# Moving ten of 31 taps of a depthwise convolution from VectorE to GpSimd, and the low halves of the weights from GpSimd to VectorE

**Profiler page.** The page is one execution under the profiler, slowest core; times in us unless marked ns, Lnnn a source line. Parts: engine busy times, 40 slices in busy tenths (PEclk is TensorE's granted clock), DMA queues, the critical chain, the costliest instruction groups (busy, mean ns, idle before and its releaser), DMA issues.

```text
span 2178.6 us, 30020 instructions
## 1 busy us (share of the span) xinstructions
PE 2091.0 (96%) x9676; PEld 1691.8 (78%) x9676; DVE 1103.5 (51%) x1441; ACT 824.5 (38%) x1120; POOL 752.4 (35%) x522
## 2 busy tenths in 40 slices
PE   7999999999999999999999997999999989999997
PEld 5877788888887777788888875888887767888885
DVE  5444444444356666545454445589855443332324
ACT  5555445222244444454222243422225225422222
POOL 3111156864034333267862142444443021101012
PEclk9999999999999999999999997999999999999998
DMA  3111134443232111243533231222322222222222
GB/s 139 59 58 58 56 128 145 164 145 116 97 106 78 58 58 59 70 142 125 192 136 105 95 112 44 97 96 96 96 96 78 91 83 77 96 96 96 97 96 97
DMA packets 59663, 214.24 MB, mean 98 GB/s; under 512 B 6624, under 2 KB 6752, under 8 KB 59488
## 3 DMA queue, kind: packets, MB, share of 16 engines
q1 hardware_dynamic: 59616, 213.63, 29.2%
HBM read 211.51 MB, written 2.10 MB: 98 GB/s over the span
## 4 chain that ended last, share of the span: by engine, by line
PE 89%; DVE 3%; issue 3%; POOL 2%; ACT 2%; DMA 1%; DVEq 0%; SPq 0%; POOLq 0%; ACTq 0%
PE G L1218 27%; PE G L1220 27%; PE G L1219 27%; PE Z L1315 2%; PE O L1371 2%; PE Z L1302 1%; PE Z L1350 1%; DVE wl L616 1%; DMA raw<-stream 1%; ACT wh L336 1%; POOL ssum L1063 1%; DVE ez L731 1%; PE O L1239 0%; PE O L1245 0%; PE Z L1389 0%
## 5 line engine op out<-in xcount | busy, mean ns | idle before, releaser
L336 ACT ACTIVATE wh<-raw 128x1024 fp32r<-128x1024 f32 x348 | 369.4, 1061 | 978.5 <-PE G L1220 912.7
L1218 PE MATMUL G<-xh,wh 128*128 128x512 f32 x1648 | 655.3, 398 | 26.7 <-DVE xl L621 9.0
L1220 PE MATMUL G<-xh,wl 128*128 128x512 f32 x1648 | 646.0, 392 | 0.0
L1219 PE MATMUL G<-xl,wh 128*128 128x512 f32 x1648 | 645.6, 392 | 0.0
L616 DVE TENSOR_TENSOR wl<-raw,wh 128x1024 fp32r<-128x1024 f32 x292 | 437.0, 1496 | 216.2 <-ACT wh L336 212.6
L1218 PE MATMUL G<-yh,wh 128*128 128x512 f32 x960 | 379.4, 395 | 16.4 <-DVE wl L616 10.4
L1218 PEld LDWEIGHTS G<-xh,wh 128*128 128x128 f32 x1648 | 311.9, 189 | 104.6 <-issue 23.8
L1220 PE MATMUL G<-yh,wl 128*128 128x512 f32 x960 | 375.7, 391 | 0.0
L1219 PE MATMUL G<-yl,wh 128*128 128x512 f32 x960 | 375.7, 391 | 0.0
L1220 PEld LDWEIGHTS G<-xh,wl 128*128 128x128 f32 x1648 | 311.7, 189 | 66.8
L1219 PEld LDWEIGHTS G<-xl,wh 128*128 128x128 f32 x1648 | 312.3, 189 | 63.4 <-issue 0.7
(11 more groups left out here) (170 smaller groups left out, 1909.0 us busy)
## 6 DMA issues: line engine op xcount, KB each, us to landing
raw<-stream SPq DMA_DIRECT2D x348, 512.0 KB, 3.3
araw<-ada_w SPq DMA_DIRECT2D x48, 512.0 KB, 4.0
h<-x_t SPq DMA_DIRECT2D x8, 256.0 KB, 7.2
out_t<-h SPq DMA_DIRECT2D x8, 256.0 KB, 2.2
con<-const_d SPq DMA_DIRECT2D x1, 1536.0 KB, 10.3
vec<-vec_d SPq DMA_DIRECT2D x1, 212.0 KB, 2.5
```

Of the source, the lines that this page charges most:

```text
L336: eng.activation(wh[s][:, :, :], raw[s][:, :, :], ACT.Copy).then_inc(w_hi, 1)
L1218: eng.matmul(G[s][:, :], wh[s][:, k, :], src_h[:, k, :], start=k == 0, stop=False)
L1219: eng.matmul(G[s][:, :], wh[s][:, k, :], src_l[:, k, :], start=False, stop=False)
L1220: mm = eng.matmul(G[s][:, :], wl[s][:, k, :], src_h[:, k, :], start=False, stop=k == kt - 1)
```

**Starting point.**

- median of 3 runs: 2181.97 us (2180.67 to 2186.32)
- the profiled execution: 2180.67 us, span of the trace 2178.6 us
- TensorE busy over the span: 2091.0 us, 96%
- VectorE, ScalarE, GpSimd busy: 51%, 38%, 35%
- stretch of the change: about 1338 to 1640 us
- in 1348 to 1635 us (287 us): TensorE 287.0, VectorE 212.3, ScalarE 90.0, GpSimd 127.4 us busy

**Reference program.**

```python
proj = jnp.einsum('bsd,de->bse', h, w_in[l])
b_s, c_s, v_s, v_c, gl_c, gate_br = jnp.split(proj, SPLITS[:-1], axis=-1)

y_a = b_s * causal_dwconv(c_s * v_s, conv_short_w[l])      # 3 taps
y_a = jnp.einsum('bsc,cd->bsd', y_a, w_short_out[l])

u = v_c * jax.nn.sigmoid(gl_c)
u = causal_dwconv(u, conv_conf_w[l]) + conv_conf_b[l]      # CONF_K = 31 taps
u = jax.nn.silu(layer_norm(u, conf_ln_g[l], conf_ln_b[l]))
y_b = jnp.einsum('bsc,cd->bsd', u, w_conf_out[l])
g_a, g_b = jnp.split(jax.nn.sigmoid(gate_br), 2, axis=-1)
mix = jnp.einsum('bsd,de->bse', g_a * y_a + g_b * y_b, w_o[l])
```

**Patch.** VectorE keeps taps 0 to 20 of each tile (`ND = 21`). Its two sums now lie in SBUF, in `acc[t]` and `rstd`, instead of PSUM. GpSimd computes taps 21 to 30 in `taps(t)` with plain `tensor_tensor` instructions: a multiplication by a weight that is broadcast along the row, into `tmp[0]` or `tmp[1]`, and an addition of `tmp[1]` to `tmp[0]`, which makes 10 multiplications and 9 additions for a tile. `conv_end` on VectorE adds its own two sums, waits for GpSimd's sum and adds it with the bias. GpSimd adds the finished tile to `ssum` (`add_u`), and starts its taps of the next tile only then. The 56 `split_lo` instructions of the stretch go to VectorE, placed before the evacuation of the product or behind it. The 3-tap convolution keeps its sum in `sq[1]` (SBUF) instead of Z[2].

```diff
-NV_OPS = CONF_K + 2
+ND = 21
+NV_OPS = ND + 1
+NP_OPS = 2 * (CONF_K - ND) - 1
...
-            chain = Z
             def taps(t, part, parts):
-                for k in range(-(-CONF_K * part // parts), -(-CONF_K * (part + 1) // parts)):
-                    total = chain[k % 2][:, :]
+                for k in range(-(-ND * part // parts), -(-ND * (part + 1) // parts)):
+                    total = tile(acc, t) if k % 2 == 0 else rstd[:, :]
                     weight = col(vec, CONF_K * t + V_CW + k)
                     window = tile(cin[:, :, k:k + SEQ], t)
+                    if k == 1:
+                        wait(eng, tap_d, NV_OPS * t)
                     if k < 2:
-                        wait(eng, tap_d, NV_OPS * t)
                         eng.tensor_scalar(total, window, weight, None, ALU.mult).then_inc(tap_d, 1)
                     else:
                         eng.wait_ge(tap_d, NV_OPS * t + k - 1)
-                        eng.scalar_tensor_tensor(tile(acc, t) if k == CONF_K - 2 else total, window, weight, total,
-                                                 ALU.mult, ALU.add).then_inc(tap_d, 1)
+                        eng.scalar_tensor_tensor(total, window, weight, total, ALU.mult, ALU.add).then_inc(tap_d, 1)

             def conv_end(t):
-                eng.wait_ge(tap_d, NV_OPS * t + CONF_K)
-                eng.scalar_tensor_tensor(tile(acc, t), chain[0][:, :], col(vec, V_CB + t), tile(acc, t), ALU.add,
-                                         ALU.add).then_inc(tap_d, 1)
-                eng.wait_ge(tap_d, NV_OPS * t + CONF_K + 1)
-                eng.tensor_tensor(ssum[:, :], ssum[:, :], tile(acc, t), ALU.add).then_inc(tap_d, 1)
+                eng.wait_ge(tap_d, NV_OPS * t + ND)
+                eng.tensor_tensor(tile(acc, t), tile(acc, t), rstd[:, :], ALU.add).then_inc(tap_d, 1)
+                eng.wait_ge(tap_p, NP_OPS * t + NP_OPS)
+                eng.wait_ge(tap_d, NV_OPS * t + NV_OPS)
+                eng.scalar_tensor_tensor(tile(acc, t), tile(acc, t), col(vec, V_CB + t), tmp[0][:, :], ALU.add,
+                                         ALU.add).then_inc(u_ready, 1)
...
# VectorE, the loops over CONF (u, s = 0 and 1), SHORT (each step) and GA:
+                    split_lo(u + 1, 0)
                     eng.wait_ge(used, 2 * u + 2)
                     eng.wait_ge(evac[0], u + 1)
                     eng.tensor_tensor(tile(cin[:, :, PADC:], n), G[1][:, :], sgt[:, :], ALU.mult).then_inc(evac[1], 1)
+                    split_lo(u + 1, 1)
...
# the 3-tap convolution
-                            eng.tensor_scalar(Z[2][:, :], cv[:, 0:SEQ], weight, None, ALU.mult).then_inc(s_tap, 1)
+                            eng.tensor_scalar(sq[1][:, :], cv[:, 0:SEQ], weight, None, ALU.mult).then_inc(s_tap, 1)
...
-                            eng.scalar_tensor_tensor((Z[2] if k == 1 else sq[1])[:, :], cv[:, k:k + SEQ], weight,
-                                                     Z[2][:, :], ALU.mult, ALU.add).then_inc(s_tap, 1)
+                            eng.scalar_tensor_tensor(sq[1][:, :], cv[:, k:k + SEQ], weight, sq[1][:, :], ALU.mult,
+                                                     ALU.add).then_inc(s_tap, 1)
...
# GpSimd
-            def split_lo(u, s):
-                eng.wait_ge(w_hi, 2 * u + s + 1)
-                eng.wait_ge(w_lo, 2 * u + s)
-                eng.tensor_tensor(wl[s][:, :, :], raw[s][:, :, :], f32(wh[s][:, :, :]), ALU.subtract).then_inc(w_lo, 1)
+            def taps(t):
+                for k in range(ND, CONF_K):
+                    m = k - ND
+                    src = tile(cin[:, :, k:k + SEQ], t)
+                    weight = col(vec, CONF_K * t + V_CW + k).to_broadcast([P, SEQ])
+                    if m == 0:
+                        wait(eng, u_ready, t)
+                        eng.tensor_tensor(tmp[0][:, :], src, weight, ALU.mult).then_inc(tap_p, 1)
+                    else:
+                        before = NP_OPS * t + 2 * m - 1
+                        eng.wait_ge(tap_p, before)
+                        eng.tensor_tensor(tmp[1][:, :], src, weight, ALU.mult).then_inc(tap_p, 1)
+                        eng.wait_ge(tap_p, before + 1)
+                        eng.tensor_tensor(tmp[0][:, :], tmp[0][:, :], tmp[1][:, :], ALU.add).then_inc(tap_p, 1)
+            def add_u(t):
+                eng.wait_ge(u_ready, t + 1)
+                wait(eng, u_added, t)
+                eng.tensor_tensor(ssum[:, :], ssum[:, :], tile(acc, t), ALU.add).then_inc(u_added, 1)
...
-            with eng.Fori(U_CONF + 1, U_GB + 1) as u:
-                for s in range(2):
-                    split_lo(u, s)
+            def conv(t):
+                eng.wait_ge(evac[1], U_CONF + t + 1)
+                taps(t)
+                add_u(t)
+            loop(eng, 0, KD, conv, peel=True)
...
# TensorE, ahead of the mean
-            eng.wait_ge(tap_d, NV_OPS * KD)
+            eng.wait_ge(u_added, KD)
```

More of the change, by code:

```diff
@@ L243, in build_program @@
         padded = sem("padded")
-        tap_d = sem("tap_d")
+        tap_d, tap_p = sem("tap_d"), sem("tap_p")
+        u_ready, u_added = sem("u_ready"), sem("u_added")
         s_tap = sem("s_tap")
@@ L952, in short @@
                     u, s = step(0)
+                    split_lo(u + 1, s)
                     taps(t, 3 * par, 6)
@@ L998, in _ @@
             eng.wait_ge(var_ready, S_MEAN + 1)
+            eng.wait_ge(u_ready, KD)
             for n in range(KD):
```

**Predicted.** TensorE was taken to bound the kernel, with VectorE becoming the bound in SHORT. The terms 65 + 8 + 15 - 1 + 2 = 89 us on 2181 gave 2270 us, range 2228 to 2305.

**Effect.** The edit cost 3.6% of the run time.

The changed kernel takes 2261.29 us (median of four runs, 2258.32 to 2264.01) against 2182.87 us for the kernel before on the same chip (median of four): ratio 1.0357, 95% interval 1.0338 to 1.0377. It is slower by 3.6%. Forecast were 2270 us and a range of 2228 to 2305. The profiled execution has a span of 2257.1 us, 78.5 more than before.

The account below looks back on a forecast made before the run.

Parts of the forecast that it names:

- TensorE has nothing to gain in the stretch: CONF, SHORT and GA: TensorE is busy for the whole window, so the change can gain next to nothing.
- VectorE's own work would fit: SHORT: VectorE alone needs 31.4 us a tile after the change, against TensorE's 32.6.
- The two march in step, 1.04 us behind an addition and 0.80 behind a multiplication: SHORT: GpSimd's SBUF reads stall VectorE's instructions with two SBUF inputs, 17.5 us a tile at 95% of meetings.
- SHORT +65: SHORT stage: VectorE takes 48.9 us a tile against TensorE's 32.6, +16.3 for each of four tiles.
- CONF +8 and GA +15: CONF and GA stages: units slowed while GpSimd works, +8 us and +15 us, for two tiles each.
- The start -1: Start of the stretch: VectorE makes the first low half in 1.23 us, GpSimd needed 2.34; -1 us.
- The clock +2 in CONF and GA: CONF and GA: TensorE granted half speed after pauses, +2 us; in SHORT costed at nothing.
- The signs to look for: Mostly SHORT: TensorE busy about two thirds, taps over 1.1 us, additions 1.5 or more; half-speed matmuls would mean wrong.
- GpSimd loses: Rival: VectorE keeps GpSimd out and waits in `conv_end`, 2235 to 2270 us; chance 0.78 shared with port in turns.
- the clock gives way too: Rival: TensorE at half speed after most pauses in SHORT, +130 us there, 2330 in all; over 2305, chance 0.07.
- milder: Rival: ten stalls of 0.6 us a tile, SHORT +20, nothing elsewhere, 2188 to 2228 us; chance 0.10.
- No slower: Rival: a meeting costs under 0.06 us, VectorE fits and all is hidden, 2180 us; chance 0.05.

Follow-up runs that it names:

- e1: The changed kernel with GpSimd executing only two instructions a tile, taps 22 to 30 left out: 2182.82 us, ratio 1.0001 to the kernel before.
- e2: The changed kernel with GpSimd's 19 tap instructions a tile replaced by memsets that only write, taps 21 to 30 left out: 2182.77 us, ratio 1.0005 to before.
- e3: The changed kernel with VectorE's running sums back in PSUM, nothing left out: 2185.51 us, ratio 1.0015 to the kernel before.
- e8: The kernel of e3 with ND = 19, so that GpSimd has 12 taps, nothing left out: 2207.94 us, ratio 1.0112 to the kernel before.

**Why the prediction was right.**

- **TensorE has nothing to gain in the stretch.** Right. e1 and e2, in which VectorE and GpSimd keep up (e1 leaves taps 22 to 30 out, e2 taps 21 to 30), come to 1.0001 and 1.0005 of before.
- **VectorE's own work would fit** (31.4 us a tile of SHORT). Right in kind; measured 30.0, its small waits included. The term was too large because the first tap of each sum, written to SBUF, takes 0.48 us undisturbed where it took 0.75 into PSUM, four times a tile.
- **The two march in step, 1.04 us behind an addition and 0.80 behind a multiplication.** Right, and the price was near: 0.83 us on average against 0.92. On the 44 slowed taps (L851) it was 0.92 too, for most of them about 1.02 behind an addition and 0.78 behind a multiplication; the average is lower because twelve low halves lost only 0.55 us each. All 20 instructions of a tile met one, not 95%. The term of 17.5 us a tile measured 16.5.
- **SHORT +65.** 54.9 measured: 30.0 + 16.5 = 46.5 us a tile in place of 48.9. These two terms are the step that was mis-sized, by 10 us in four tiles. With the whole 1.29 and 1.05 us for a meeting the miss would have been larger: no meeting in SHORT cost VectorE GpSimd's whole length.
- **CONF +8 and GA +15.** 10.6 and 10.1 by the cuts, about 7.4 and 14.6 for the same matmuls. That looks exact, but is so by luck: these terms were for waits, and TensorE's idle time grew by 5.4 us in CONF (5.8 from 0.4) and by 9.7 in GA, 15 against 23. The rest is the clock, below. In CONF the critical piece reads as forecast: a low half, six slowed taps (two of them first taps), the next low half (1.99 us), then TensorE, at 1390 to 1403.6 us.
- **The start -1.** It was -0.5: TensorE waited 2.43 us in place of 2.89. The low half came 0.9 us sooner and was done at 1340.38, but TensorE started at 1341.06 only; ScalarE's read of the bank ended at 1340.96, which I take to be the cause.
- **The clock +2 in CONF and GA.** It cost more, some 7 us: that is what is left of 7.4 and 14.6 when the 15 us of idle time are taken off. One pause of 3.5 us in CONF was followed by half speed for 4.7 us (0.50, 1.2 GHz), 2.4 us of work; in GA the granted clock was 0.50 at 1631 and at 1696 us. Another place lies where I had put nothing: behind the stretch, after a wait for a low half that ended at 1735, TensorE ran at 0.51 for 4.7 us. Before, it did not at this place. That is 2.3 of the 2.7 us behind the stretch.

```profile
1738.80:1743.50 4.70, 4.70 (x13) 3.67 (x12) 1.83 (x2) 0.00 (x0) 1.34 (x2) 0.51 0.16 46
...
1404.20:1408.90 4.70, 4.70 (x13) 3.64 (x12) 4.70 (x4) 1.28 (x1) 4.21 (x4) 0.50 0.69 223
...
1631.00:1634.00 3.00, 3.00 (x8) 2.34 (x7) 3.00 (x3) 0.00 (x0) 2.72 (x3) 0.50 0.49 175
1696.00:1699.00 3.00, 3.00 (x7) 2.42 (x8) 3.00 (x5) 0.00 (x0) 0.00 (x0) 0.50 0.48 175
```

- **The signs to look for.** TensorE was to be busy for two thirds of SHORT; it was for 81%. The granted clock there is 0.91: some matmuls of SHORT did run at half speed (0.50 in 1502 to 1507 us, for one), which I had named as a sign of being wrong, and TensorE was busy for 150 us in place of 131. I had put the cost of this at nothing, and that held: VectorE was busy for 183 of 186 us, and none of its waits in SHORT is for TensorE. The other signs are there: taps over 1.1 us, additions of GpSimd at 1.64, VectorE without idle time, GpSimd idle for 30% of a tile, no wait for GpSimd in `conv_end`.
- **The rivals.** "GpSimd loses" would have shown waits in `conv_end`; there are none. Of "the clock gives way too" the half speed came in part, but TensorE stayed ahead of VectorE; "milder" did not come. "No slower" needed a price under 0.06 us.

**What to carry to other kernels.**

Before moving elementwise work to GpSimd, look at what both engines read. Where VectorE's instruction reads two SBUF tiles, each GpSimd instruction that reads SBUF stopped it once here, for its own length less about 0.3 us (0.83 us for instructions of 1.04 and 1.29, 2.06 us for one of 2.34), so that each engine fitting by itself says nothing. An operand in PSUM removes the meeting (e3), and then the two loads can be balanced, each against the bound, GpSimd's too (e8). GpSimd's load has to be taken at the length that its instructions have while they meet VectorE's (1.65 us for an addition in e3), not at 1.29.

**What the runs showed of the hardware that I had not expected.**

A multiplication of 128x512 by a scalar column takes 0.475 us when it goes from SBUF to SBUF, where the same form into PSUM took 0.745; but GpSimd stops it although it has one SBUF tile as input, and a GpSimd instruction that only writes does so too (e2). Minimum, median and maximum in ns over the whole trace:

```profile
L973 DVE TENSOR_SCALAR sq<-cv,vec x8: 475/866/1259, 1449.1 to 1613.1; 128x512 f32<-128x512 f32 x8
```

In the prediction I had counted these among the instructions that GpSimd does not stop. By the Trainium skill (SBUF — State Buffer, section Who interferes with whom) such an instruction can enter a two-port mode and then contends; the 475 ns and the stops agree, the one behind a memset in e2 too.

A `tensor_tensor` on GpSimd whose second operand is one column broadcast over 512 takes 1.04 us where a full operand takes 1.29, as the estimate of 1.05 had it.
